# A two-layer transformer step in split fp32: early weight parts, prompt lows on VectorE, and nine moved waits

**Profile.** One profiled execution on the slowest core, in us unless ns is written; L12 is line 12 of the kernel. 1 busy time (PEld: TensorE's weight loads), 2 busy tenths in 40 slices (PEclk: granted clock), 3 DMA queues, 4 the chain that ended last, 5 costly groups with the idle time before them and its releaser, 6 DMA issues.

```text
span 3215.7 us, 45526 instructions
## 1 busy us (share of the span) xinstructions
PE 3126.3 (97%) x16409; PEld 2707.3 (84%) x16409; DVE 2149.1 (67%) x3021; ACT 1104.2 (34%) x1498; POOL 204.6 (6%) x223
## 2 busy tenths in 40 slices
PE   7999998999999999999999999899999999999999
PEld 2687656889898998989989986688989899898997
DVE  2367665798988989989877887575636553433335
ACT  2122333533232332323344234353333233232333
POOL 0020132100000000000001303210000000000000
PEclk9999999999999999999999999999999999999999
DMA  9775574466667766676654331334545544434343
GB/s 349 274 229 183 200 267 159 132 225 218 207 218 233 232 219 206 216 236 232 217 192 147 112 115 53 113 124 149 171 141 171 171 137 124 131 125 130 125 127 140
DMA packets 380411, 574.86 MB, mean 179 GB/s; under 512 B 17880, under 2 KB 194768, under 8 KB 378864
## 3 DMA queue, kind: packets, MB, share of 16 engines
q1 hardware_dynamic: 376640, 560.02, 53.3%
q10 hardware_dynamic: 2288, 8.78, 0.7%
q0 software_dynamic: 1344, 4.33, 0.4%
HBM read 569.32 MB, written 3.74 MB: 178 GB/s over the span
## 4 chain that ended last, share of the span: by engine, by line
PE 82%; DVE 8%; issue 5%; DMA 3%; ACT 2%; POOL 0%; SPq 0%; DVEq 0%; ACTq 0%; POOLq 0%
PE ps L1544 40%; PE ps L1553 35%; DVE ada_sums L996 2%; DMA ada_raw<-in_w_ada_dram 2%; DVE w_lo L959 1%; PE ps L1650 1%; PE ps L1673 1%; PE ps L1735 1%; PE ps L1861 1%; PE ps L1849 1%; PE ps L1835 1%; PE ps L1822 1%; DVE x L1061 1%; DMA raw<-in_w_in_dram 0%; ACT w_hi L641 0%
## 5 line engine op out<-in xcount | busy, mean ns | idle before, releaser
L959 DVE TENSOR_TENSOR w_lo<-raw,w_hi 128x1024 fp32r<-128x1024 f32 x660 | 809.1, 1231 | 726.3 <-ACT w_hi L641 691.1
L641 ACT ACTIVATE w_hi<-raw 128x1024 fp32r<-128x1024 f32 x660 | 697.4, 1058 | 1458.7 <-PE ps L1553 759.5
L1544 PE MATMUL ps<-h_hi,w_hi 128*128 128x384 f32 x2752 | 927.0, 337 | 4.5 <-DVE h_lo L1103 1.9
L1544 PE MATMUL ps<-h_hi,w_lo 128*128 128x384 f32 x2752 | 922.2, 335 | 0.0
L1544 PE MATMUL ps<-h_lo,w_hi 128*128 128x384 f32 x2752 | 922.2, 335 | 0.0
L1553 PE MATMUL ps<-w_hi,hid_hi 128*128 128x512 f32 x1500 | 586.7, 391 | 5.7 <-DVE facc L1466 5.7
L1553 PE MATMUL ps<-w_lo,hid_hi 128*128 128x512 f32 x1500 | 585.0, 390 | 0.0
L1553 PE MATMUL ps<-w_hi,hid_lo 128*128 128x512 f32 x1500 | 585.0, 390 | 0.0
L996 DVE SCALAR_TENSOR_TENSOR ada_sums<-ada_raw,cond_all,ada_sums 128x512 f32<-128x512 f32 x840 | 575.1, 745 | 0.0
L1544 PEld LDWEIGHTS ps<-h_hi,w_hi 128*128 128x128 f32 x2752 | 518.4, 188 | 24.3 <-issue 16.7
L1544 PEld LDWEIGHTS ps<-h_lo,w_hi 128*128 128x128 f32 x2752 | 518.4, 188 | 1.1
(11 more groups left out here) (229 smaller groups left out, 2107.6 us busy)
## 6 DMA issues: line engine op xcount, KB each, us to landing
raw<-in_w_mlp_dram SPq DMA_DIRECT2D x512, 512.0 KB, 3.9
ada_raw<-in_w_ada_dram SPq DMA_DIRECT2D x360, 512.0 KB, 4.7
raw<-in_w_in_dram SPq DMA_DIRECT2D x96, 512.0 KB, 5.1
raw<-in_w_out_dram SPq DMA_DIRECT2D x64, 512.0 KB, 3.8
ada_aside<-in_w_ada_dram SPq DMA_DIRECT2D x24, 512.0 KB, 10.5
out_dram<-x SPq DMA_DIRECT2D x6, 512.0 KB, 2.6
x<-in_x_sample_dram SPq DMA_DIRECT2D x1, 2048.0 KB, 10.2
pw_w<-in_w_conv_pw_dram POOLq DMA_DIRECT2D x2, 1024.0 KB, 7.1
```

The costliest lines, as they stand in the source:

```text
L641: nc.scalar.activation(dst[:, j % 4, :, :], raw[:, j % 4, :, :], ACT.Copy).then_inc(hi_ready, 1)
L959: nc.vector.tensor_tensor(low[:, j % 4, :, :], raw[:, j % 4, :, :], high[:, j % 4, :, :].bitcast(F32), ALU.subtract).then_inc(lo_ready, 1)
L1544: last = nc.tensor.matmul(ps[:, 2 * pair + t, 0:TOK], w[:, j % 4, k, P * t:P * t + P], v[:, kt + k, :], start=begin and k == 0 and i == 0, ...
```

**Timings so far.**

| | value |
|---|---|
| median of 3 runs | 3216.38 us |
| profiled execution, its own time | 3218.05 us |
| span of the profile | 3215.7 us |
| TensorE busy | 3126.3 us (97%) |
| VectorE busy | 2149.1 us (67%) |
| ScalarE busy | 1104.2 us (34%) |
| GpSimd busy | 204.6 us (6%) |
| mean granted clock of TensorE | 0.992 |

**Computes.**

```python
def trunk_layer(x, cvec, ctx_kv, lp):
    mods = jnp.split(jax.nn.silu(cvec) @ lp['w_ada'] + lp['b_ada'], 6, axis=-1)
    sh1, sc1, g1, sh2, sc2, g2 = [m[:, None, :] for m in mods]
    h = rms_norm(x, lp['g_pre1']) * (1.0 + sc1) + sh1
    z = h @ lp['w_in']                     # 2048 -> 3072: q, k, v, pool, conv
    ...                                    # attention, pooling mixer, conv mixer
    mix = jnp.concatenate([attn, pool, conv], axis=-1) @ lp['w_out']
    x = x + g1 * rms_norm(mix, lp['g_post1'])
    h = rms_norm(x, lp['g_pre2']) * (1.0 + sc2) + sh2
    f = jnp.square(jax.nn.relu(h @ lp['w_mlp1'])) @ lp['w_mlp2']      # 2048 -> 8192 -> 2048
    x = x + g2 * rms_norm(f, lp['g_post2'])
    return x, kv_out
```

**Patch.**

- The three closings: the first three units of the next stage are prepared by `early_units` before the adds of the third column, and no longer at the head of `close_stage`; the counts of the fourth unit are skewed by `TAIL_SKEW` to match. The low parts of the prompt tile are made by VectorE (`low_ctx`) and no longer by GpSimd (`ctx_lows`).
- `turn_x` issues the first tile's second group ahead of the wait for the third diagonal, and `keep_warm` runs four narrow multiplications there in place of one and four wide ones.
- The first nine pieces of the second half of the output projection are woven into the last attention steps (`out_piece`).
- Layer 1's late conditioning turn (`turn_sums`, `block_mods`) comes some units later; VectorE waits for the zeroed accumulator at its first use; the last unit of the input projection is prepared later, after the gate's function.

```diff
@@ sync: one unit later or earlier in the count @@
-            def load_unit(j, q, src, wait=True):
-                if wait:
-                    sp.wait_ge(lo_ready, 4 * q + j - 3)
+            def load_unit(j, q, src, skew=0):
+                sp.wait_ge(lo_ready, 4 * q + (j - 3 + skew))
...
@@ gpsimd @@
-            def ctx_lows(p):
-                for g in range(4):
-                    kts = slice(4 * g, 4 * g + 4)
-                    pool.wait_ge(gate_done, 12 * p)
-                    pool.wait_ge(ctx_hi, 4 * (p - 1) + g + 1)
-                    nc.gpsimd.tensor_tensor(h_lo[:, kts, tokens(0)], full[:, kts, tokens(0)], h_hi[:, kts, tokens(0)].bitcast(F32),
-                                            ALU.subtract).then_inc(ctx_lo, 1)
...
-                    ctx_lows(2 * layer)
...
-                ctx_lows(2 * layer + 1)
@@ scalar: last_quads @@
+                        if n == 2 and j == 3 and r < 2 * DEPTH - 1:
+                            for i in range(3):
+                                act.wait_ge(unit_used, 4 * (q0 + 2) + i + 1)
+                                w_high(i, q0 + 4)
@@ scalar: close_stage @@
-                for j in range(3):
-                    act.wait_ge(unit_used, 4 * (q - 1) + j + 1)
-                    w_high(j, q + 1)
@@ scalar: end of the input projection @@
-                eight_units(quad(layer, Q_IN + 10), two_out(4), before={3: center_squares, 5: ln_root, 6: silu_gate})
+                def last_out():
+                    copy_out(1, 6)
+                    silu_gate()
+                eight_units(quad(layer, Q_IN + 10), {3: lambda: copy_out(0, 4), 7: last_out}, 7, {3: center_squares, 5: ln_root})
...
+                w_high(7, quad(layer, Q_IN + 11))
@@ vector @@
+            def early_units(q):
+                for j in range(3):
+                    w_low(j, q, False, -1)
...
+            def low_ctx(p, g):
+                dve.wait_ge(ctx_hi, 4 * (p - 1) + g + 1)
+                kts = slice(4 * g, 4 * g + 4)
+                nc.vector.tensor_tensor(h_lo[:, kts, 0:CTX], full[:, kts, 0:CTX], h_hi[:, kts, 0:CTX].bitcast(F32),
+                                        ALU.subtract).then_inc(ctx_lo, 1)
...
@@ vector: close_stage @@
-                for j in range(3):
-                    w_low(j, q)
...
                 modulate_ctx(p, 3, *how)
+                low_ctx(p, 0)
                 modulate_lat(p, 0, *how)
                 low_lat(p, 0)
+                low_ctx(p, 1)
                 modulate_lat(p, 1, *how)
+                low_lat(p, 1)
                 w_low(3, q)
-                low_lat(p, 1)
                 for g in (2, 3):
                     modulate_lat(p, g, *how)
+                    low_ctx(p, g)
                     low_lat(p, g)
@@ vector: the late block's modulation, from before the convolution into the third unit after it @@
-                if not first:
-                    block_mods(TURNS + LATE_TURNS, 1, 0, 1, 4 * LATE_BLOCK)
...
+                    late = {3: [lambda: block_mods(TURNS + LATE_TURNS, 1, 0, 1, 4 * LATE_BLOCK)]}
+                    eight_units(quad(layer, Q_IN + 4) + i * 2, late if i == 0 and not first else None, after)
@@ vector: output projection, and alike in the last MLP chunk @@
                         if j == 3:
+                            if n == 2:
+                                early_units(q + 2)
                             for t in range(TT):
                                 add_f(2 * layer, n, t, first_half)
-                        w_low(j, q + 1, n == 2 and j < 3)
+                        w_low(j, q + 1, n == 2 and j < 3, TAIL_SKEW if n == 2 and j == 3 else 0)
@@ vector: MLP @@
+                    if n == 0 and t == 0:
+                        dve.wait_ge(facc_zero, layer + 1)
...
-                dve.wait_ge(facc_zero, layer + 1)
@@ tensor: turn_x @@
-                keep_warm(FILL[0], BANK_ADA)
                 pe.wait_ge(xn_ready, 3 * (p - 1) + 2)
                 turn_lat(1, 0)
-                keep_warm(FILL[1], BANK_ADA)
+                turn_lat(1, 1)
+                keep_warm(FILL, LAT_BANKS[0][0])
                 pe.wait_ge(xn_ready, 3 * (p - 1) + 3)
                 turn_lat(2, 0).then_inc(xt_ready, 1)
-                for g in range(1, 4):
+                turn_lat(2, 1).then_inc(xt_ready, 1)
+                for g in (2, 3):
...
@@ tensor: input projection of layer 1 @@
-                    turn_sums(wide_before(0, 4, 3, 2), 1)
...
+                    two_blocks(quad(layer, Q_IN + 4), blk(layer, B_IN + 4), after={1: lambda: turn_sums(wide_before(0, 4, 3, 2), 1)})
@@ tensor: attention @@
+                def out_piece(c):
+                    j, t = divmod(c - 48, TT)
+                    q = quad(layer, Q_OUT + 4)
+                    if t == 0:
+                        pe.wait_ge(lo_ready, 4 * q + (j + 1))
+                        pe.wait_ge(o_done, done + 6 * (j + 1))
+                    if j == 0:
+                        pe.wait_ge(side_free, 12 * layer + 9 + t + 1)
+                    last = unit_tok(j, q, 2 * j, h_hi, h_lo, t, j == 0, False)
+                    if t == 2:
+                        last.then_inc(unit_used, 1)
...
-                        if 2 * i + AHEAD < 48:
-                            side_piece(2 * i + AHEAD)
+                        any_piece(2 * i + AHEAD)
...
+                    if i < LAST + 2:
+                        if i >= LAST:
+                            any_piece(2 * i + AHEAD)
+                        any_piece(2 * i + 1 + AHEAD)
...
+                    if i == LAST + 1:
+                        any_piece(2 * i + 2 + AHEAD)
...
-                for i in range(LAST):
+                for i in range(LAST + 3):
                     step(i)
                 def out_before(n, j):
                     if n == 0:
-                        if j < 3:
-                            step(LAST + j)
-                        pe.wait_ge(o_done, done + 6 * (j + 1))
+                        pe.wait_ge(o_done, done + LAST)
```

More of the change, by code:

```diff
@@ L85 @@
 LATE_TURNS = 8
+TAIL_SKEW = 3
 WIDE_BLOCKS = ({0: ((0, 20, 1), (1, 0, 2), (1, 1, 2)), 4: ((1, 8, 3), (1, 9, 3), (1, 10, 3))},
@@ L135 @@
 LAT_BANKS = ((0, 1), (2, 7), (4, 5), (6, 3))
-FILL = (1, 4)
+FILL = 4
 LATE_BLOCK = 19
@@ L421, in part, with load_blocks @@
                 return w[layer, bass.ds(row, 512), bass.ds(col, UC)].rearrange("(k p) n -> p k n", p=P)
-            def load_blocks(layer, w, q, col, ada):
+            def load_blocks(layer, w, q, col, ada, first_ada=False):
                 for j in range(8):
                     load_unit(j, q, part(w, layer, 512 * (j % 4), col + UC * (j // 4)))
-                    if ada is not None:
-                        load_ada(ada[0], ada[1], j // 4, j % 4)
+                    if ada is not None and j >= 4:
+                        load_ada(0, ada, 0, j % 4)
+                    elif ada is not None and not first_ada:
+                        load_ada(0, ada - 2, 1, j)
             for g, w in enumerate((c_ctx, c[0])):
@@ L452, in _ @@
                 if first:
-                    load_blocks(0, w_in, 2, CA0 * P + 2 * UC, (0, ADA_CU))
+                    load_blocks(0, w_in, 2, CA0 * P + 2 * UC, ADA_CU, True)
                 else:
@@ L456, in _ @@
                         for u in range(8):
-                            load_unit(u, quad(layer, Q_IN) + 2 * b, part(w_in, layer, 512 * (u % 4), CA0 * P + 2 * b * UC + UC * (u // 4)))
+                            load_unit(u, quad(layer, Q_IN) + 2 * b, part(w_in, layer, 512 * (u % 4), CA0 * P + 2 * b * UC + UC * (u // 4)),
+                                      TAIL_SKEW if b == 0 and u == 3 else 0)
                             if u % 2 == 0:
@@ L460, in _ @@
                 for k, tile in enumerate((PU0, K0)):
-                    load_blocks(layer, w_in, quad(layer, Q_IN + 4) + k * 2, tile * P, (0, ADA_QKV + k * 2) if first else None)
+                    load_blocks(layer, w_in, quad(layer, Q_IN + 4) + k * 2, tile * P, ADA_QKV + k * 2 if first else None)
                 with sp.Fori(0, 2) as i:
                     load_blocks(layer, w_in, quad(layer, Q_IN + 8) + i * 2, i * 2 * UC,
-                                (0, ADA_QKV + 4 + i * 2) if first else None)
+                                i * 2 + (ADA_QKV + 4) if first else None)
                 def load_out(i, half, j):
@@ L483, in _ @@
                         load_out(0, 0, j)
+                        load_ada(0, ADA_QKV + 6, 1, j)
                     with sp.Fori(0, 3) as i:
@@ L503, in load_chunk @@
                             if k < 4:
-                                load_unit(j, q, part(w_mlp1, layer, 512 * j, i * (CHUNK * P) + (lo * CHUNK * P + UC * k)))
+                                load_unit(j, q, part(w_mlp1, layer, 512 * j, i * (CHUNK * P) + (lo * CHUNK * P + UC * k)),
+                                          TAIL_SKEW if first_chunk and k == 0 and j == 3 else 0)
                             else:
@@ L953, in _, with w_low @@
```

(67 more changed lines are left out.)

**Effect.** Faster: a run takes 1.4% less time than it did.

The changed kernel takes 3169.59 us (median of four, 3167.41 to 3171.6) against 3216.11 us for the kernel before (median of four): ratio 0.9855, 95% interval 0.9838 to 0.9872. That is 46.5 us faster, far outside the predicted range of 3190 to 3208 us. The profiled execution's span is 3167.6 us, 48.1 us less than before.

What follows compares the result with a forecast made beforehand. The prediction took TensorE to bound the kernel, busy 3126.3 of 3215.7 us. Its terms (7, 8, 3.4 and 2 us) summed to 20 us of gain, 17 kept, giving 3199 us, between 3190 and 3208.

Steps and rivals of the forecast that it cites:

- the sum: Whole kernel: closings 7 us, attention ends 8, late turn 3.4, two smaller moves 2; 20 us of gain, 17 kept.
- case for a slower kernel: VectorE limits the next stage's later units, unfilled stretch loses clock: closings cost 3 us more each; 3225 us, slower chance 0.03.
- The attention's ends: Ends of both attentions: output-projection pieces fill TensorE idle times of 1.71, 1.88 and 1.96 us; 4 us a layer, 8 in all.
- a new wait of 1.4: Ends of both attentions: the last unit then waits about 1.4 us for the last head's low part.
- The late turn: Layer 1's late modulation turn: 3.4 us of waiting on VectorE go, as the turn comes after another unit.
- the reordered end of the input projection: End of the input projection: reordering gives perhaps 2 us together with the moved wait for the zeroed accumulator.
- the accumulator's wait: VectorE's moved wait for the zeroed accumulator: perhaps 2 us together with the reordered end of the input projection.
- The closings: Three closings: low parts made earlier and transposes ahead of the wait gain 2.3 us each, 7 in all.
- low parts made early: Each closing: VectorE's chain begins about 1.8 us sooner, of which about 1.4 us arrive at TensorE.
- transposes moved ahead: Each closing: eight of 56 transpose pieces go ahead of the wait for the third diagonal, 0.9 us more.

**Why the prediction was wrong: right places, half of their worth, and one place not seen.**

The forecast was 17 us of gain, to 3199 us; 46.5 us came. The main cause of the measured outcome is that TensorE's short waits went in three places, and with them the half-speed clock (1.2 GHz and not 2.4) that had come with them: the load order in layer 0's input projection (11.2 us), the weaving at both ends of attention (8.6 and 7.7 us) and layer 1's late conditioning turn (7.1 us), together 34.6 of the 48.1 us by which the spans of the two traces differ. Put back one at a time they cost 12.3, 8.9 and 8.7, and 6.2 us in those same stretches. Of the 34.6 us, 22.0 are idle time of TensorE that is gone, and 12.6 are busy time that shrank with nearly the same work, which is the clock: of full-speed time 15.4 us were withheld in these stretches before, and none after.

**Every gap in the sum was priced at its length, and none at the clock around and after it.** This step failed most: the 12.6 us of shorter busy time had no term in the sum, and the clock stood only in the prediction's case for a slower kernel. The mean granted clock of 0.992 over 3215.7 us already says that 25.7 us of full-speed time were lost somewhere; at 0.997 over 3167.6 us it is 9.5. The stretch from 510 to 530 us ran at a mean clock of 0.74, with gaps of 1.71, 1.88 and 1.96 us just before and in it, each of which looked harmless, and 1768 to 1776 us at 0.57, from the end of one wait of 3.4 us on. With the gaps filled both places are at 1.00; with the weaving alone undone the end of the attention is at 0.66. The Trainium skill, in "TensorE: Matmul & The Clock Gate", section "What's actually happening", says that the array runs at 1.2 GHz when idle and at 2.4 GHz when busy; the traces agree, with half clock behind waits and full clock where they are filled.

**The attention's ends** were put at 4 us a layer, gaps of 5.6 us less a new wait of 1.4. The new wait was 1.27 us, well judged. The gain was 8.6 and 7.7 us: TensorE's idle time fell by 5.0 and 5.2 us, a little more than the 4 that were put down, and the clock came on top. **The late turn** was put at its wait of 3.4 us and gave 7.1; put back alone it cost 6.2, of which 3.4 were the wait.

**The order of the conditioning loads was not priced at all.** The prediction spoke of the reordered end of the input projection, 2 us together with the accumulator's wait, and passed over a few lines that move each conditioning load four units back in the queue. The queue's own waits showed it: 167.8 of the 209.0 us of that stretch went by in conditioning loads that waited for TensorE to free their slot, while weight loads behind them, whose slots were free, could not go. ScalarE waited 128.6 us in that stretch for weights to land, the convolution on VectorE ended late, and TensorE idled 4.08 and 3.66 us and ran at a mean clock of 0.82 between 300 and 318 us. Of the 11.2 us, 7.7 are those waits. With only this order put back the kernel took 3183.06 us against 3219.8 for the kernel before, and the stretch 210.1 us and not 197.8.

**The closings** were put at 2.3 us each, from low parts made early (1.4) and transposes moved ahead (0.9). Both terms are as sized: the third diagonal is begun 1.46 us sooner after the first transpose, and 5.62 us follow it and not 6.52. Each closing gained 3.2 us, as the diagonal itself also fell from 1.16 to 0.29 us with GpSimd idle, which the prediction did not have. With only the prompt lows back on GpSimd it took 1.16 us again, started 0.2 us into a GpSimd subtraction of 1.26 us. The Trainium skill, in "SBUF — State Buffer", section "SBUF: two separate sides", states that GpSimd and some VectorE operations (those in a two-port mode, or with two inputs in SBUF) use one port pair, that whichever starts first holds it for its whole instruction, and that the other is blocked. These rows agree: the subtraction ran from 577.90 to 579.16 us, and the diagonal, begun at 578.09, was done at 579.25.

**That a gain in a closing is a gain of the kernel** failed in the two before an MLP. VectorE has no idle time of over 0.25 us from the closing's last low part to the work that TensorE first waits for, the first accumulation in layer 0 and the conditioning turn in layer 1. So TensorE arrives 3.2 us earlier and waits longer: 3.7 and 3.8 us, and 2.7 and 1.9 with the old closings. The prediction had VectorE as what the next stage waits for only in its case for a slower kernel. With all three closings put back the two MLPs were 3.9 and 2.8 us shorter, against 9.7 us more in the closings, so about 3.0 us are left of them, and the span was 3168.5 us, 0.9 above the changed kernel's (3.1 us of the difference were a shorter start). That is also why VectorE's wait for the zeroed accumulator, one of two terms put at 2 us together, was worth more: with it alone put back, TensorE's first wait on the accumulator ended 2.0 us later and the turn in layer 1 1.6 us later. It was not worth the whole 6.0 us that VectorE waits, as two of its operations take 4.98 us beside GpSimd's zeroing and 0.88 us after it.

**Moving the prompt lows to VectorE**, one of the parts that the change is named for, brings nothing that can be measured: with them alone back on GpSimd the kernel took 3167.52 us, ratio 0.9839 (0.9823 to 0.9856) against 0.9855 (0.9838 to 0.9872).

What stays open: by the stretches of the traces the parts undone one at a time, each with what it gave back elsewhere, return about 43 us of 48 (12.3 for the load order, 17.7 for the weaving, 6.2 for the late turn, 3.0 for the closings, 3.4 for the accumulator's wait). As ratios to the kernel before, the medians of the same five kernels return only about 31 us of 46.5; but each of these differences is uncertain by some 8 us, and the changed kernel was not timed together with them, so the medians alone would not rank the smaller parts. From a closing's first transpose to the first accumulation 4.9 us were gained in layer 0, of which the closings give 1.2 and the moved wait 2.0 when undone alone. The remaining 1.6 us probably come from an order that was never put back alone: VectorE now makes the fourth unit's low part later, its wait of 2.13 us for that unit's high part is gone, and the zeroing of the accumulator starts 2.0 us earlier even with the rest of the closing as before.

**What to carry to other kernels.**

Before pricing a wait of a TensorE-bound kernel, read the granted clock in a window around it and behind it: waits of 1 to 4 us were worth up to about twice their length here, though not each of them. Multiply (1 - mean clock) by the span first; if the product is larger than the gain that one hopes for, find where it lies. In an in-order load queue, put a load whose slot frees late behind those whose slots are free already, and look at the queue's own waits even when no engine's wait names it. And a gain in front of a stage that another engine bounds is mostly turned into that engine's wait.

**What the runs showed of the hardware.**

- No single idle time of TensorE of over 2.0 us stood in the end of layer 0's attention, yet the mean granted clock was 0.74 over 20 us, and 0.66 with the weaving undone. With gaps of 1.09, 0.48 and 1.27 us there it was 1.00.
- A VectorE operation of 0.29 us (a 128 x 128 scaling) took 1.16 us beside a GpSimd subtraction of 1.26 us that had started 0.2 us before it. Two VectorE operations of 0.88 us together (128 x 512, scaled) took 4.98 us beside a GpSimd memset of 5.24 us that had started 0.9 us before them.
- Waits of about the same length were followed by different clocks, and why stays open. TensorE waits 3.8 us on layer 1's conditioning turn in the changed kernel, and 2140 to 2152 us run at a clock of 0.72 (first row below); with the prompt lows on GpSimd the wait is 1.1 us, but a wait of 2.2 us in the closing before it is followed by a clock of 0.83 from 2090 to 2100 us (second row), where the first closing's equal wait cost nothing of the kind.

```profile
2140.00:2152.00 12.00, 8.19 (x41) 7.86 (x40) 8.60 (x10) 1.06 (x1) 0.00 (x0) 0.72 0.44 139
```

```profile
2090.00:2100.00 10.00, 7.83 (x53) 7.72 (x53) 7.30 (x15) 7.84 (x17) 2.98 (x2) 0.83 0.45 157
```
